# Hybrid decoder step on one Trainium2 core: x is normed block by block beside projection tiles 2 and 3, and the memory tokens' keys and values move beside tiles 6 and 7

## The edit

The tiles 0 and 1 and the small columns work on raw x (times the norm weight) as before. Then VectorE makes normed x (x times weight times x_rstd) block by block, ScalarE takes its high part and VectorE its low part, over the old blocks, and tiles 2 and 3 run block by block together behind it. From tile 2 on, ScalarE reads the projection tiles out of PSUM: twice for a convolution tile (a plain copy and the first tap), once with SiLU for a gate tile, and no factor is multiplied in. The convolution of tiles 0 and 1 and the history terms stand behind tile 3. The memory tokens' squares go from GpSimd to ScalarE, and TensorE adds them up; that stands beside tiles 4 and 5, and the split of the memory tokens and their keys and values beside tiles 6 and 7, four units after each half tile. At the start the second weight unit is split after the first block of x, units 2 and 3 are split one and two blocks of x later, and the loads of the constants and the small weights are queued later. The diff, cut to its core:

```diff
+T_MEM = 6
...
-    items = [("const",), ("xunit", 0), ("xunit", 1)]
+    items = [("const",), ("xunit", 0), ("xh", 0), ("xunit", 1)]
     for k in range(KT):
-        items += [("xh", k)] + [("xunit", k - 2)] * (k in (4, 5)) + [("proj", 0, k), ("proj", 1, k)]
-    items += [("xrstd",), ("setup",), ("small",)] + [("post", 0, s) for s in range(6)]
-
+        items += [("xh", k)] * (k > 0) + [("xunit", 2)] * (k == 5) + [("xunit", 3)] * (k == 7) + [("proj", 0, k), ("proj", 1, k)]
+    items += [("xrstd",), ("setup",), ("small",), ("xunit", 4), ("xunit", 5), ("post", 0, 0), ("post", 1, 0)]
+    for k in range(KT):
+        items += [("xn", k)] + [("xunit", 6)] * (k == 5) + [("xunit", 7)] * (k == 7) + [("proj", 2, k), ("proj", 3, k)]
+    items += [("xend",)]
+    for n in range(2):
+        items += [("post", n, s) for s in range(1, 7)]
+    items += [("post", 2, s) for s in range(6)]
+
+    msq = [("msq", k) for k in range(KT)]
     mh = [("mh", k) for k in range(KT)]
-    early = [("msq",), ("smallturn",), PAUSE, PAUSE, ("smallpost",)] + mh[:5] + [("smallpost2",)] + mh[5:9] + [("smallcum",)]
-    early += mh[9:11] + [("smallend",)] + mh[11:13] + [("mrstd",)] + mh[13:15] + [PAUSE, ("mcol",), mh[15]]
-    items += spread(proj_items(2, EARLY_SSD), early)
-
-    for it in proj_items(EARLY_SSD, T_KV):
+    early = [("smallturn",), PAUSE, PAUSE, ("smallpost",)] + msq[:8] + [("smallpost2",), PAUSE, PAUSE, ("smallexp",)] + msq[8:12]
+    early += [("smallcum",)] + msq[12:14] + [("smallend",)] + msq[14:] + [("mrstd",)] + mh[:2] + [PAUSE, ("mcol",)] + mh[2:6]
+    items += spread(proj_items(EARLY_SSD, T_MEM), early)
+
+    for it in proj_items(T_MEM, T_KV):
         items.append(it)
         if it[0] == "proj" and it[2] % 8 == 7:
-            u = 4 * (it[1] - EARLY_SSD) + it[2] // 8 * 2
-            items += [("kv", u), ("kv", u + 1)]
+            for u in range(4 * (2 * (it[1] - T_MEM) + it[2] // 8), 4 * (2 * (it[1] - T_MEM) + it[2] // 8) + 4):
+                items += mh[u + 6:u + 7] + [("kv", u)]
...
+    x_w = conv_a
...
+        if g in (2, 3, 6, 7):
+            return w_first[g % 2][0][:, :]
...
-        if g in (4, 5):
+        if g < 10:
...
+    def tile_out(n):
+
+        if n < 2:
+            return sem("first_read"), n + 1
+        return sem("tile_read"), n - 1
...
+            elif k == "xh" and it[1] == 1:
                 spe.dma_start(csts[:, :, :], I["csts"]).then_inc(sem("csts_in"), 16)
                 spe.dma_start(wsm_raw[:, :, :], I["w_small"]).then_inc(sem("wsm_in"), 16)
             elif k == "xrstd":
                 spe.dma_start(ident_f, I["ident"]).then_inc(sem("ident_in"), 16)
                 spe.dma_start(hist3[:, :, :, :], I["hist"]).then_inc(sem("hist_in"), 16)
                 spe.dma_start(mem_t[:, :, :], I["mem_t"][:, 0:KT // 2, :]).then_inc(sem("mem_in"), 16)
+            elif k == "xend":
+                spe.wait_ge(*upto("x_w", KT))
                 spe.dma_start(mem_t2[:, :, :], I["mem_t"][:, KT // 2:, :]).then_inc(sem("mem2_in"), 16)
...
-            elif k == "mrstd":
-                pe.wait_ge(*upto("m_acc", KT))
-                pe.wait_ge(*upto("small_copied", 1))
-                one(side[1][:, 0:MEM_T], ones, m_acc[:, :]).then_inc(sem("m_ss"), 1)
...
+            elif k == "msq":
+                kk = it[1]
+                if kk == 0:
+                    pe.wait_ge(*upto("small_copied", 1))
+                pe.wait_ge(*upto("m_sq", kk + 1))
+                mm(side[1][:, 0:MEM_T], ones, m_sq[:, kk % 2, :], start=kk == 0, stop=kk == KT - 1).then_inc(sem("m_sq_used"), 1)
...
+                pe.wait_ge(*upto("m_hi", kk + 1))
+                pe.wait_ge(*upto("m_lo", kk + 1))
                 if kk == 0:
-                    pe.wait_ge(*upto("m_hi", KT))
-                    pe.wait_ge(*upto("m_lo", KT))
                     pe.wait_ge(*upto("m_col", 1))
...
-                last.then_inc(sem("small_ps"), 1)
+                    last.then_inc(sem("small_ps"), 1)
...
-                if n == 0:
-                    pe.wait_ge(*upto("x_hi", kk + 1))
-                    pe.wait_ge(*upto("x_lo", kk + 1))
+                if n in (0, 2):
+                    pe.wait_ge(*upto("x_hi", KT * (n // 2) + kk + 1))
+                    pe.wait_ge(*upto("x_lo", KT * (n // 2) + kk + 1))
                 if kk == 0 and n >= 2:
-                    pe.wait_ge(*upto("tile_read", n - 1))
+                    pe.wait_ge(*tile_out(n - 2))
...
+                A(m_col[:, 0:1], eps[:, 0:1], ACT.Copy)
...
+            elif k == "xn":
+                kk = it[1]
+                act.wait_ge(*upto("small_ps", kk + 1))
+                act.wait_ge(*upto("x_w", kk + 1))
+                A(h_hi[:, kk, :], x_w[:, kk % 2, :], ACT.Copy).then_inc(sem("x_hi"), 1)
+            elif k == "msq":
+                kk = it[1]
+                if kk == 0:
+                    act.wait_ge(*upto("hist_step", 5))
+                act.wait_ge(*upto("mem_in" if kk < 8 else "mem2_in", 16))
+                if kk >= 2:
+                    act.wait_ge(*upto("m_sq_used", kk - 1))
+                A(m_sq[:, kk % 2, :], mem_t[:, kk, :] if kk < 8 else mem_t2[:, kk - 8, :], ACT.Square).then_inc(sem("m_sq"), 1)
             elif k == "mrstd":
...
+                if s == 0 and n >= 2:
+                    act.wait_ge(*upto("unit_used", tile_units(n)))
                 if kind in ("ssd", "gdn"):
                     ci, sq = conv_index(n), conv_at[n]
                     b = buf(n)
-                    if s == 1:
+                    bias = conv_b[:, i:i + 1] if kind == "ssd" else 0.0
+                    if s == 1 and n < 2:
+                        act.wait_ge(*tile_out(n))
+                        act.wait_ge(*upto("x_lo", 2 * KT))
+                        A(conv_a[:, b, :], conv_u[:, b, :], ACT.Identity, scale=conv_w[:, ci, 3:4], bias=bias).then_inc(sem("conv_id"), 1)
+                    if s == 0 and n >= 2:
                         conv_before, z_before = before_in_buf(n, ("ssd", "gdn")), before_in_buf(n, ("z",))
-                        act.wait_ge(*upto("tile_read", n + 1))
-                        if conv_before is not None:
-                            act.wait_ge(*upto("tap_done", 4 * (conv_at[conv_before] + 1)))
-                            act.wait_ge(*upto("conv_out", conv_at[conv_before] + 1))
-                        elif b == 1:
-                            act.wait_ge(*upto("hist_step", 5))
+                        act.wait_ge(*upto("tap_done", 4 * (conv_at[conv_before] + 1)))
+                        act.wait_ge(*upto("tail_done", 2 * (conv_at[conv_before] + 1)))
+                        act.wait_ge(*upto("conv_out", conv_at[conv_before] + 1))
                         if z_before is not None:
                             act.wait_ge(*upto("z_gated", z_at[z_before] + 1))
                             act.wait_ge(*upto("z_dec", z_at[z_before] + 1))
-                        bias = conv_b[:, i:i + 1] if kind == "ssd" else 0.0
-                        A(conv_a[:, b, :], conv_u[:, b, :], ACT.Identity, scale=conv_w[:, ci, 3:4], bias=bias).then_inc(sem("conv_id"), 1)
-                    elif s == 5:
+                        A(halves(conv_u[:, b, :]), proj_ps(n), ACT.Copy).then_inc(sem("conv_u"), 1)
+                        A(halves(conv_a[:, b, :]), proj_ps(n), ACT.Identity, scale=conv_w[:, ci, 3:4], bias=bias).then_inc(sem("tile_read"), 1)
+                    elif s == (6 if n < 2 else 5):
...
+                elif kind == "qm":
+                    if s == 0:
+                        A(halves(y_raw[:, 16 + i, :]), proj_ps(n), ACT.Copy)
+                        A(dec[:, NCONV + i, :], proj_ps(n)[:, 0, 0:DB], ACT.Copy).then_inc(sem("tile_read"), 1)
+                elif kind == "z" and s == 0:
                     b = buf(n)
-                    act.wait_ge(*upto("tile_read", n + 1))
-                    A(conv_a[:, b, :], conv_a[:, b, :], ACT.Silu).then_inc(sem("z_silu"), 1)
+                    conv_before, z_before = before_in_buf(n, ("ssd", "gdn")), before_in_buf(n, ("z",))
+                    if conv_before is not None:
+                        act.wait_ge(*upto("conv_out", conv_at[conv_before] + 1))
+                        act.wait_ge(*upto("tap_done", 4 * (conv_at[conv_before] + 1)))
+                    if z_before is not None:
+                        act.wait_ge(*upto("z_gated", z_at[z_before] + 1))
+                        act.wait_ge(*upto("z_dec", z_at[z_before] + 1))
+                    A(halves(conv_a[:, b, :]), proj_ps(n), ACT.Silu).then_inc(sem("tile_read"), 1)
...
+            elif k == "xn":
+                kk = it[1]
+                if kk == 0:
+                    dve.wait_ge(*upto("x_ss", 1))
+                    dve.wait_ge(*upto("rstd", 1))
+                else:
+                    dve.wait_ge(*upto("x_lo", KT + kk - 1)) if kk > 1 else None
+                V.scalar_tensor_tensor(x_w[:, kk % 2, :], x_t[:, kk, :], norm_w[:, kk:kk + 1], x_rstd[:, :], ALU.mult, ALU.mult).then_inc(sem("x_w"), 1)
```

(83 more changed lines are left out.)

53 lines of the change are left out of this document (9 added, 44 removed).

## What the kernel has to compute

```python
def rmsnorm(x, w):
    xf = x.astype(jnp.float32)
    y = xf * lax.rsqrt(jnp.mean(xf * xf, axis=-1, keepdims=True) + EPS)
    return (y * w.astype(jnp.float32)).astype(x.dtype)
...
def mixer(x, mem_k, mem_v, ...):
    h = rmsnorm(x, norm_w)
    proj = jnp.einsum('bld,de->ble', h, w_in)      # 2048 -> 1536 + 16 + 3072 + 8 + 8 + 512 + 2560
    xbc_in, dt_raw, qkv_in, b_raw, a_raw, q_mem, z = jnp.split(proj, splits, axis=-1)
    xbc, ssd_conv_new = causal_conv(ssd_conv_prev, xbc_in, ssd_conv_w, ssd_conv_b)   # 4 taps, SiLU
    dt = jax.nn.softplus(dt_raw.astype(f32) + ssd_dt_bias.astype(f32))
    ...                                            # SSD heads, gated DeltaNet heads
    y_mem = ...                                    # attention into 256 memory tokens
    y = y * mix_norm_w.astype(f32) * jax.nn.silu(z.astype(f32))
    out = jnp.einsum('ble,ed->bld', y.astype(x.dtype), w_out)
    return x + out, ...
...
kv = jnp.einsum('bmd,de->bme', rmsnorm(mem_prompt, mem_norm_w[l]), w_mem_kv[l])
```

## Baseline

| | before |
|---|---|
| time, median of 3 runs (lowest to highest) | 1467.01 us (1460.83 to 1467.93) |
| the profiled execution: its time, its span | 1462.25 us, 1460.1 us |
| mean granted TensorE clock of it | 0.978 of full speed |
| PE (TensorE) busy | 1330.4 us, 91% |
| DVE (VectorE) busy | 788.4 us, 54% |
| ACT (ScalarE) busy | 611.7 us, 42% |
| POOL (GpSimd) busy | 444.9 us, 30% |
| bytes moved by DMA | 161.26 MB, mean 110 GB/s |

### Its profile

One profiled execution on the slowest core, in us unless ns is written; L12 is line 12 of the kernel. 1 busy time (PEld: TensorE's weight loads), 2 busy tenths in 40 slices (PEclk: granted clock), 3 DMA queues, 4 the chain that ended last, 5 costly groups with the idle time before them and its releaser, 6 DMA issues.

```text
span 1460.1 us, 26074 instructions
## 1 busy us (share of the span) xinstructions
PE 1330.4 (91%) x10569; PEld 1281.0 (88%) x10569; DVE 788.4 (54%) x1345; ACT 611.7 (42%) x1186; POOL 444.9 (30%) x457
## 2 busy tenths in 40 slices
PE   6789989899999899898989989999999799997995
PEld 6789989779888889888888889999989799997995
DVE  6763345422666354746657483534354757665554
ACT  7463346422434253524343533334352543344553
POOL 0520010103444354535444452635340312112112
PEclk9989999999999899999999999999999999999998
DMA  8134442262111213231423122222222266666662
GB/s 306 43 102 130 144 160 58 62 188 80 48 45 49 67 59 104 73 102 48 144 60 102 60 88 60 73 61 73 74 59 64 74 242 205 225 221 199 189 180 100
DMA packets 48406, 161.26 MB, mean 110 GB/s; under 512 B 5296, under 2 KB 10832, under 8 KB 48032
## 3 DMA queue, kind: packets, MB, share of 16 engines
q1 hardware_dynamic: 39344, 130.77, 29.3%
q10 hardware_dynamic: 8832, 28.33, 5.5%
q0 software_dynamic: 112, 0.50, 0.1%
HBM read 144.32 MB, written 15.26 MB: 109 GB/s over the span
## 4 chain that ended last, share of the span: by engine, by line
PE 72%; DVE 11%; ACT 7%; issue 5%; POOL 1%; DMA 1%; SPq 1%; ACTq 1%; DVEq 0%; POOLq 0%
PE ps L873 36%; PE ps L1175 15%; PE ps L772 11%; DVE s_st L1953 2%; PE ps L829 2%; PE ps L833 2%; DVE d_junk L1962 1%; PE ps L1143 1%; PE ps L1125 1%; ACT w_hi L1205 1%; ACT g_e L1386 1%; DVE fin L2060 1%; DMA w_raw<-in_w_in 1%; DVE g_p L1875 1%; DVE conv_a L1759 1%
## 5 line engine op out<-in xcount | busy, mean ns | idle before, releaser
L873 PE MATMUL ps<-h_hi,w_hi 128*128 128x260 f32 x1888 | 414.9, 302 | 39.5 <-issue 21.0
L873 PE MATMUL ps<-h_lo,w_hi 128*128 128x260 f32 x1888 | 384.2, 285 | 0.0
L873 PE MATMUL ps<-h_hi,w_lo 128*128 128x260 f32 x1888 | 383.8, 285 | 0.0
L1205 ACT ACTIVATE w_hi<-w_raw 128x512 fp32r<-128x512 f32 x428 | 256.4, 624 | 288.0 <-PE ps L873 137.6
L873 PEld LDWEIGHTS ps<-h_hi,w_hi 128*128 128x128 f32 x1888 | 296.6, 193 | 52.8 <-issue 43.4
L2072 POOL TENSOR_TENSOR w_lo<-w_raw,w_hi 128x512 fp32r<-128x512 f32 x156 | 209.8, 1353 | 311.6 <-ACT w_hi L1205 311.4
L873 PEld LDWEIGHTS ps<-h_lo,w_hi 128*128 128x128 f32 x1888 | 296.7, 192 | 0.0
L873 PEld LDWEIGHTS ps<-h_hi,w_lo 128*128 128x128 f32 x1888 | 295.6, 191 | 0.0
L1591 DVE TENSOR_TENSOR w_lo<-w_raw,w_hi 128x512 fp32r<-128x512 f32 x272 | 187.0, 711 | 143.6 <-ACT w_hi L1205 141.8
L1175 PE MATMUL ps<-y_hi,w_hi 128*128 128x260 f32 x640 | 185.2, 289 | 12.7 <-issue 4.9
L1175 PE MATMUL ps<-y_lo,w_hi 128*128 128x260 f32 x640 | 183.2, 286 | 0.0
(11 more groups left out here) (366 smaller groups left out, 1924.2 us busy)
## 6 DMA issues: line engine op xcount, KB each, us to landing
w_raw<-in_w_in SPq DMA_DIRECT2D x120, 512.0 KB, 3.6
w_raw<-in_w_out SPq DMA_DIRECT2D x80, 512.0 KB, 4.2
w_raw<-in_w_mem SPq DMA_DIRECT2D x16, 512.0 KB, 3.6
x_t<-in_x_t SPq DMA_DIRECT2D x8, 520.0 KB, 9.6
fin<-in_x_t SPq DMA_DIRECT2D x8, 520.0 KB, 5.7
out_y_t<-fin SPq DMA_DIRECT2D x16, 260.0 KB, 2.3
c_kv<-in_c_k ACTq DMA_DIRECT2D x8, 512.0 KB, 6.0
c_kv<-in_c_v ACTq DMA_DIRECT2D x8, 512.0 KB, 4.2
```

The lines of the kernel that those rows point to most:

```text
L873: last = mm(out[:, hf, :], w, a[:, kk, HALF * hf:HALF * hf + HALF], start=(kk == 0 and j == 0), stop=(kk == KT - 1 and j == 2))
L1205: A(w_hi_of(g)[:, s], raw[:, g % NRAW, s], ACT.Copy).then_inc(sem("w_hi_done"), 1)
```

## On the chip

The kernel needs nearly the same time, 0.44% less.

The change made the kernel a little faster: 1459.88 us (11 runs, 1456.87 to 1464.44) against 1465.44 us for the kernel before (11 runs, 1460.83 to 1473.99), a ratio of 0.9956 with a 95% interval of 0.9941 to 0.9970. The difference of the medians is 5.6 us. The profiled execution took 1456.87 us, with a span of 1455.1 us.

The account below looks back on a forecast made before the run. TensorE was taken to set the pace where the change acts. Terms of -4, -2.5, -2.5 and +2 us at the start and -4 us later sum to -11 us: 1456 us, range 1444 to 1466 us.

Parts of the forecast that it names:

- the forecast's likeliest case: Whole kernel: faster than the kernel before by over 0.5%, chance 0.70.
- The step on the later stages: After the start: ScalarE takes over about 50 read-outs from VectorE, shortening TensorE's many small waits for VectorE, -4 us.
- The step on the start: Projection start: tiles 2 and 3 nearly dense, TensorE's gap moved to tile 4 and shortened, -7 us against the other side.
- the moved wait: TensorE's 12.35 us wait between tiles 2 and 3 becomes about 8 us ahead of tile 4, -4 us.
- the slow matmuls behind it: The matmuls after TensorE's wait, 0.22 us each instead of 0.12 us: about -2.5 us.
- the earlier x: At the start, the later split of weight units 2 and 3 lets x go on, -2.5 us.
- the squares and side chains: Beside tiles 4 and 5, the squares' 16 matmuls and the side chains cost +2 us.

## Looking back

### Why the prediction was right in its time and wrong in its reasons

The kernel was forecast at 1456 us, 11 us faster; it took 1459.88 us, 5.6 us faster than the kernel before measured beside it. The time lies in the range and the side was right, but two errors of opposite sign largely cancelled: the new start, counted as a gain of 7 us, gained nothing, and the later stages gave more than twice the 4 us counted for them. The range of 1444 to 1466 us also held the kernel before (1465.44 us), and the forecast's likeliest case, faster by over 0.5%, was met only about: 0.44%, and 0.54% when the same kernel was run again (1460.32 against 1467.99 us). That the time came out close is luck.

**The main cause** of the gain is where ScalarE computes the gate tiles' SiLU. In the kernel before it stood between two exponentials in six of the eight DeltaNet heads, and each time ScalarE loaded the SiLU table and then the exponential table back, 1.28 us each; in five of them this was on the path of the head. The change moved the SiLU into the read-out, three blocks of matmuls earlier, ahead of the head's exponentials. These 12 of the 50 table loads between the decode attention and the output projection went, and that stretch fell from 876.0 to 866.2 us. With the SiLU put back those three blocks later (and everything else left with ScalarE, the taps one step later) the 12 loads were back, the stretch took 880.0 us, and the kernel 1466.6 us, 0.9995 of the kernel before; without that one move the same kernel took 1456.24 us, 0.9921. The kernel before had it in its profile, in the chain of waits at the first head (from 514 to 524 us):

```profile
518.53 0.19 ACT g_s L1394
518.74 1.28 ACT L1339
520.04 0.64 ACT conv_a L1339
520.67 0.52 ACT w_hi L1205
...
521.22 1.28 ACT L1400
522.52 0.60 ACT g_qg L1400
```

The rows of 1.28 us at L1339 and L1400, which name no tile, are table loads, on the chain. In five heads the chain holds such a pair, 11.2 us together (1.28 and 1.28 in two, 1.28 and 0.74 in three: the rest of the second load is off the chain). The SiLU between them, 0.64 us each time, moved with them, and no run parts it from the loads: shown is that this one move makes the gain, argued from the chain is that the loads are the larger part of it.

**The step on the later stages** said that the reads leaving VectorE would give 4 us, as TensorE's waits for VectorE there were small and many. The size was too small and the reason was wrong. With all those reads away from VectorE but the table loads back, nothing was gained over the kernel before (1466.6 us; the same start with VectorE reading took 1468.61). With only the gate tiles read by ScalarE, and VectorE reading all convolution tiles, the kernel took 1459.86 us, 0.9947 of the kernel before: most of the gain. Up to about 4 us may be VectorE's reads (from the decode attention to the output projection 871.4 us, against 867.7 with all reads on ScalarE), near the 2.8 us by which two profiles of the changed kernel differ. The forecast counted waits by who released them last, and took the one named (VectorE) for the cause. The delay began further up the chain, on ScalarE.

**The step on the start** put the moved wait at -4 us, the slow matmuls behind it at -2.5, the earlier x at -2.5 and the squares and side chains at +2: -7 in all. Measured up to the decode attention: +6.3. These lines of the timelines of VectorE and TensorE in the kernel before show what the wait was and when tile 4 began:

```profile
46.93 0.69 DVE L1749 TENSOR_TENSOR conv_u<-ps,x_rstd 128x520 f32<-128x520 f32 x1
...
74.72 1.25 DVE L1591 TENSOR_TENSOR w_lo<-w_raw,w_hi 128x512 fp32r<-128x512 f32 x1
...
76.07 0.77 PE L873 MATMUL ps<-h_hi,w_hi 128*128 128x260 f32 x2 [12.35 <-issue]
...
91.87 0.47 PE L873 MATMUL ps<-h_hi,w_hi 128*128 128x260 f32 x2 [0.79 <-issue]
```

In the changed kernel tile 4 began here:

```profile
82.07 0.77 PE L880 MATMUL ps<-h_hi,w_hi 128*128 128x260 f32 x2 [9.13 <-ACT conv_a L1342]
```

- The cause of the wait ahead of tile 3 in the kernel before was misread. The forecast named tile 1's read-out, late in VectorE's queue. That read-out (L1749) was over at 47.62 us. What ended last, 0.10 us before tile 3's first matmul at 76.07, was the low part of tile 3's own first weight unit (L1591, its second half), which stood behind the softplus chain in the same queue. Whether placing that split earlier would have closed the wait, no run shows.
- Up to tile 4 the new start was ahead: TensorE began that tile at 82.07 us against 91.87 before, 9.8 us earlier. The loss came after that. From there to the last key/value matmul the changed kernel took 105.5 us against 90.3, so the squares and side chains, counted at +2, are the step that failed, with the slow matmuls: +15.2 measured. Of these 6.9 us are the squares, about 3 the 30 matmuls at 0.22 us instead of 0.12 (an estimate from these rows), and 2.3 the waits for the first square and for the memory norm; the rest is not parted.
- The wait ahead of a tile shrank from 12.35 to 9.1 us, near the forecast of 8.
- The sum of x's squares came 4.3 us earlier (39.37 to 35.07 us), better than the 2.5 forecast.
- The slow matmuls did not go. They stand behind the new wait, at a granted clock of 0.56 of full speed from 76 to 91.4 us. This gain was counted and is not there.
- The squares were mis-sized. A float32 matmul of 256 columns took 0.43 us, 6.9 us for 16; at the 0.12 of the float32r matmuls they would be 1.9 us, about all that was counted. Rounded to float32r they took 0.12 us, the key/value stage came 2.1 us earlier, and the kernel took 1455.78 us, 0.9927 of the kernel before. The Trainium skill, page "FP8 and Floating Point Precision", section "TensorE Precision Notes", says that true FP32 goes through the array in four passes; the trace comes near, with 0.43 us against 0.12, 3.6 times.
- The put-off work (history terms, convolutions of the first tiles, softplus) lasts until 91 us whatever its order. With tile 2's read-out placed earlier the wait ahead of tile 4 fell to 5.3 us, but with two later waits it was 9.9 us in all, and the total stayed (1459.42 us).

The new start alone, with VectorE reading all tiles, took 1468.61 us, 1.001 (0.999 to 1.003) of the kernel before: it costs up to about 2 us in the medians and gains nothing. The read-out alone, on the old start, took 1455.40 us, 0.9927 of the kernel before.

### What to carry to other kernels

Before moving work between two engines, follow the chain of waits to table loads on ScalarE: a function of another table placed between two steps of a dependent chain costs two loads there, and moving it by a few positions may be worth more than the move between engines (here about 10 us against at most about 4). Price a matmul by a row of the same data type: float32 cost 3.6 times as much as float32r here. A wait that is closed by putting work off comes back where that work is first needed; look for the first instruction that needs its result, and see whether that one moves. Where the trace names no releaser for a wait, list what the kernel waits for at that place and when each of these was ready: the last one is the cause.

### What the runs showed of the hardware

- A table load took 1.283 us every time, and the next instruction followed after 0.02 us. The Trainium skill, page "ScalarE: Activation LUTs", section "What ACT_TABLE_LOAD costs", has the 1283 ns and adds a drain of 1380 ns for every switch to another set. The first figure agrees. The second does not show here: at the first head of the kernel with the late SiLU an activation ends at 523.55 us and the load starts at 523.56, and its SiLU starts at 524.86. The measured pair of loads costs 2.6 us; by the page's figures it would be 5.3, an estimate.
- ScalarE read a PSUM tile of 128 by 520 in 0.60 us (copy) and 0.70 us (scale and bias), VectorE with a multiply in 0.69 us.
- VectorE's small operations on 128 by 160 elements took 0.64 us (tensor with scalar) and 0.85 us (two tensors) between 66 and 71 us in the kernel before, and 0.24 and 0.33 us in the changed kernel at 96 to 99 us. They are the same operations. In the first case GpSimd was squaring the memory tokens at the same time, in the second it was idle; but an earlier one of that kind in the kernel before (at 54.77 us) took 0.24 us beside GpSimd too. The Trainium skill, page "GPSIMD Engine Reference", section "Specifications", says that GpSimd shares its SBUF interfaces with VectorE and contends with VectorE's instructions that have two SBUF inputs or a 2-port mode; the traces agree in kind, but no run here isolated it.
